# Sum of squares at six norms: one product over eight blocks, or a product over seven and one over the last

### What is the reference?

```python
def rms_norm(x, g):
    xf = x.astype(jnp.float32)
    y = xf * lax.rsqrt(jnp.mean(xf * xf, axis=-1, keepdims=True) + NORM_EPS)
    return (y * g.astype(jnp.float32)).astype(x.dtype)

# first block, twice
    y_l = jnp.concatenate([y_rwkv_l.astype(x.dtype), y_conv_l, y_attn_l], axis=-1) @ w_out
    x = x + gate[:, None, :] * rms_norm(y_l, post_g)

# second block, twice
        x = x + rmsnorm(m, norm_mix_post[layer])
        h = rmsnorm(x, norm_ffn_pre[layer])
        f = swiglu(h, ffn_w_gate[layer], ffn_w_up[layer], ffn_w_down[layer])
        x = x + rmsnorm(f, norm_ffn_post[layer])
```

### Which lines change?

In the last turn of a stage with such a norm, VectorE no longer adds the second output block's squares to `total`. TensorE, behind the last matmul of its last unit and still in the same phase, waits for the seventh addition and multiplies ones with `total` into PW[2], opening the accumulation. The product at the beginning of the next phase takes ones and the ring's second slot, which holds the last block's squares, and closes the accumulation. An fp32 product of the same shape is thereby done twice where it was done once.

```diff
@@ -311,6 +311,8 @@
                             last_mm = pe.matmul(acc, whi[:, u % 2, k, :], rlo[:, k0 + k, s0:s1], start=False, stop=b)
                     last_mm.then_inc(S("w_used"), 1)
             run_turns(pe, st, do)
+            if "after_pe" in st:
+                st["after_pe"](pe)
...
@@ -796,7 +798,7 @@
 
             ring = place_at(f"msq_{name}", [P, 2, TOK], 0)
             total = place_at(f"msum_{name}", [P, TOK], 6 * K1)
-            added = Signal("squares_added", NB)
+            added = Signal("squares_added", NB - 1)
...
@@ -808,6 +810,8 @@
             st = make_stage(ev)
 
             def add(eng, i, o):
+                if isinstance(i, int) and i == st["iters"] - 1 and o == 1:
+                    return
                 w = st["ntok"]
                 eng.wait_ge(S(f"evac_done{o % 2}"), i + (st["o0"] // 2 + 1))
                 eng.tensor_tensor(total[:, 0:w], total[:, 0:w], ring[:, o, 0:w], ALU.add)
@@ -820,7 +824,12 @@
 
             def table(a):
                 a.preload_act_table_set("natural_log_exp_and_others")
-            return st, total, dict(dve=zero, act=table)
+            def all_but_last(e):
+                e.wait_ge(added.sem, added.at(NB - 1))
+                for s0, s1 in SEGS[st["ntok"]]:
+                    e.matmul(PW[2][:, s0:s1], ones, total[:, s0:s1], start=True, stop=False)
+            st["after_pe"] = all_but_last
+            return st, ring[:, 1, :], dict(dve=zero, act=table)
...
@@ -841,7 +850,7 @@
 
             def pe(e):
                 for s0, s1 in segs:
-                    ins = e.matmul(PW[2][:, s0:s1], ones, total[:, s0:s1], start=True, stop=True)
+                    ins = e.matmul(PW[2][:, s0:s1], ones, last[:, s0:s1], start=False, stop=True)
                 ins.then_inc(summed.sem, 1)
...
@@ -935,7 +944,7 @@
                 return ap.rearrange("p (a b) -> p a b", a=2)
 
             def pe(self, e):
-                e.matmul(PW[2][:, 0:SEQ], ones, self.total[:, 0:SEQ], start=True, stop=True).then_inc(self.summed1.sem, 1)
+                e.matmul(PW[2][:, 0:SEQ], ones, self.last[:, 0:SEQ], start=False, stop=True).then_inc(self.summed1.sem, 1)
```

More of the change, by code:

```diff
@@ L829, in norm_buffers, with post_norm @@
                     arena(f"rstd_{name}", [P, TOK], off=o + 9 * K1), arena(f"tmp_{name}", [P, 2, TOK], off=o + 12 * K1))
-        def post_norm(name, m, total, ntok, gcol):
+        def post_norm(name, m, last, ntok, gcol):
             segs = SEGS[ntok]
@@ L916, in build_program, with __init__ @@
         class Ramp:
-            def __init__(self, name, m, total, gpost, gpre, into):
-                self.m, self.total, self.gpost, self.gpre, self.into = m, total, gpost, gpre, into
+            def __init__(self, name, m, last, gpost, gpre, into):
+                self.m, self.last, self.gpost, self.gpre, self.into = m, last, gpost, gpre, into
                 spare = lambda j: xT[:, 2 * j:2 * j + 2, SEQ:TOK]
@@ L2223, in build_program @@
             m = arena(f"m{l}", [P, NB, TOK], off=24 * K1)
-            st, total, zero = squares_beside(f"{l}", m, in_arena,
+            st, last, zero = squares_beside(f"{l}", m, in_arena,
                                              lambda ev: plain(f"wout{l}", t["w_out"][l], 0, 8, n, (hhi, hlo), ev))
@@ L2227, in build_program, with attn2 @@
             if full:
-                before = [post_norm(f"{l}", m, total, n, v(2))]
+                before = [post_norm(f"{l}", m, last, n, v(2))]
         b2 = lambda name, base=0: (lambda b: VC[:, 2, B2ROW[name] + base + b:B2ROW[name] + base + b + 1])
-        def attn2(m, total, gpost):
+        def attn2(m, last, gpost):
             TR, STEPS, HALF = 8, 32, 3
@@ L2270, in attn2 @@
             g0, o0, nu = st["g0"], st["o0"], st["U"]
-            ramp = Ramp("mix0", m, total, gpost, b2("mix_pre"), h2)
+            ramp = Ramp("mix0", m, last, gpost, b2("mix_pre"), h2)
             def evacuated(o):
@@ L2559, in attn2, with ffn @@
             return mhi, mlo
-        def ffn(l, m, total, gpost):
+        def ffn(l, m, last, gpost):
             fhi = place(f"fhi{l}", [P, FB, SEQ], F32R, at=at_mix)
@@ L2566, in ffn @@
             wg, wu, wd = (kview(t[n_][l]) for n_ in ("ffn_w_gate_2", "ffn_w_up_2", "ffn_w_down_2"))
-            ramp = Ramp(f"ffn{l}", m, total, gpost, b2("ffn_pre", 8 * l), (hhi, hlo))
+            ramp = Ramp(f"ffn{l}", m, last, gpost, b2("ffn_pre", 8 * l), (hhi, hlo))
             silu, used = Signal("ffn_silu", FB), Signal("ffn_gated", FB)
@@ L2616, in ffn, with recurrent @@
             in_arena2 = lambda name, shape, off: arena2(name, shape, off=16 * K1 + off)
-            st, total, zero = squares_beside(f"f{l}", m, in_arena2, lambda ev: add_stage(
+            st, last, zero = squares_beside(f"f{l}", m, in_arena2, lambda ev: add_stage(
                 f"down{l}", body, NB // 2, SEQ, (fhi, flo), [("act", ev)] * 2))
             stream_phase(st, before=[zero])
-            return m, total
-        def recurrent(m, total, gpost):
+            return m, last
+        def recurrent(m, last, gpost):
             w = kview(t["rg_w_in_2"][0])
@@ L2643, in recurrent @@
             g0, o0, nu = st["g0"], st["o0"], st["U"]
-            ramp = Ramp("mix1", m, total, gpost, b2("mix_pre", 8), h2)
+            ramp = Ramp("mix1", m, last, gpost, b2("mix_pre", 8), h2)
             def evacuated(o):
@@ L2844, in recurrent @@
             return mhi, mlo
-        mixed = attn2(m, total, lambda b: v(2)(b, 0))
+        mixed = attn2(m, last, lambda b: v(2)(b, 0))
         m0 = arena("mo0", [P, NB, SEQ], off=8 * K1)
-        st, total, zero = squares_beside("b20", m0, in_arena, lambda ev: plain("wout2", t["attn_w_out_2"][0], 0, 8, SEQ,
+        st, last, zero = squares_beside("b20", m0, in_arena, lambda ev: plain("wout2", t["attn_w_out_2"][0], 0, 8, SEQ,
                                                                                mixed, ev))
         stream_phase(st, before=[zero])
-        m, total = ffn(0, m0, total, b2("mix_post"))
-        mixed = recurrent(m, total, b2("ffn_post"))
+        m, last = ffn(0, m0, last, b2("mix_post"))
+        mixed = recurrent(m, last, b2("ffn_post"))
         m1 = arena("mo1", [P, NB, SEQ], off=24 * K1)
-        st, total, zero = squares_beside("b21", m1, in_arena, lambda ev: plain("wout3", t["rg_w_out_2"][0], 0, 8, SEQ,
+        st, last, zero = squares_beside("b21", m1, in_arena, lambda ev: plain("wout3", t["rg_w_out_2"][0], 0, 8, SEQ,
                                                                                mixed, ev))
         stream_phase(st, before=[zero])
-        m, total = ffn(1, m1, total, b2("mix_post", 8))
+        m, last = ffn(1, m1, last, b2("mix_post", 8))
         ffn_gain = b2("ffn_post", 8)
-        last = post_norm("ffn1", m, total, SEQ, lambda b, s: ffn_gain(b))
-        phase("last norm", **{e: last[e] for e in ("pe", "act", "dve")})
+        norm = post_norm("ffn1", m, last, SEQ, lambda b, s: ffn_gain(b))
+        phase("last norm", **{e: norm[e] for e in ("pe", "act", "dve")})
         otok = arena("otok", [P, 4, D])
```

### What did one profiled run look like?

How to read it: one execution, slowest core, us unless ns; L and a number is a source line. 1 busy time by engine, 2 the same in 40 slices (tenths; PEclk the granted TensorE clock), 3 DMA queues, 4 the chain that set the end, 5 groups by cost and what they waited for, 6 DMA issues and landing times. The chain is left out here.

```text
span 2686.0 us, 48219 instructions
## 1 busy us (share of the span) xinstructions
PE 2393.3 (89%) x20006; PEld 1875.8 (70%) x20006; DVE 1354.5 (50%) x2166; ACT 997.3 (37%) x1663; POOL 129.1 (5%) x197
## 2 busy tenths in 40 slices
PE   7998999787969998888888988999998978999996
PEld 5776677677747666677656656788786656788785
DVE  5346544454464653555457763555424654455423
ACT  3234443344343444244445553322223454222221
POOL 0000000331000000143000000000000000000000
PEclk9999999899989999999989998999999998999998
DMA  7711011000102111100131112233333212233331
GB/s 276 256 43 37 27 44 56 18 5 4 47 28 83 40 33 52 54 4 4 43 92 56 55 40 71 65 99 94 92 92 106 63 55 71 74 98 94 90 94 67
DMA packets 299967, 182.53 MB, mean 68 GB/s; under 512 B 5226, under 2 KB 284412, under 8 KB 299660
## 3 DMA queue, kind: packets, MB, share of 16 engines
q1 hardware_dynamic: 286364, 150.50, 19.1%
q10 hardware_dynamic: 12480, 25.17, 2.6%
q0 software_dynamic: 944, 4.27, 0.4%
HBM read 177.80 MB, written 2.12 MB: 67 GB/s over the span
## 5 line engine op out<-in xcount | busy, mean ns | idle before, releaser
L245 DVE TENSOR_TENSOR wlo<-wraw,whi 128x1024 fp32r<-128x1024 f32 (+1 forms) x276 | 333.7, 1209 | 438.3 <-ACT whi L238 419.2
L238 ACT ACTIVATE whi<-wraw 128x1024 fp32r<-128x1024 f32 (+1 forms) x276 | 287.4, 1043 | 269.0 <-PE PW L311 255.8
L397 PE MATMUL PW<-hhi,whi 128*128 128x512 f32 (+1 forms) x880 | 326.8, 371 | 11.1 <-DVEq L2893 7.0
L309 PE MATMUL PW<-hhi,whi 128*128 128x512 f32 (+1 forms) x840 | 322.5, 384 | 8.6 <-DVE wlo L245 8.6
L310 PE MATMUL PW<-hhi,wlo 128*128 128x512 f32 (+1 forms) x840 | 322.3, 384 | 0.0
L311 PE MATMUL PW<-hlo,whi 128*128 128x512 f32 (+1 forms) x840 | 322.1, 383 | 0.0
L398 PE MATMUL PW<-hhi,wlo 128*128 128x512 f32 (+1 forms) x880 | 308.2, 350 | 0.0
L399 PE MATMUL PW<-hlo,whi 128*128 128x512 f32 (+1 forms) x880 | 307.9, 350 | 0.0
L397 PEld LDWEIGHTS PW<-hhi,whi 128*128 128x128 f32 x880 | 169.7, 193 | 57.1 <-issue 23.6
L309 PEld LDWEIGHTS PW<-hhi,whi 128*128 128x128 f32 x840 | 158.8, 189 | 40.6 <-issue 9.5
L398 PEld LDWEIGHTS PW<-hhi,wlo 128*128 128x128 f32 x880 | 170.0, 193 | 22.3 <-issue 3.8
(11 more groups left out here) (424 smaller groups left out, 4349.3 us busy)
## 6 DMA issues: line engine op xcount, KB each, us to landing
wraw<-in_w_in SPq DMA_DIRECT2D x68, 512.0 KB, 3.9
mod_w<-in_mod_w ACTq DMA_DIRECT2D x12, 2048.0 KB, 11.0
wraw<-in_ffn_w_gate SPq DMA_DIRECT2D x44, 512.0 KB, 3.7
wraw<-in_ffn_w_up SPq DMA_DIRECT2D x44, 512.0 KB, 3.7
wraw<-in_ffn_w_down SPq DMA_DIRECT2D x32, 512.0 KB, 3.9
wraw<-in_attn_w_in SPq DMA_DIRECT2D x24, 512.0 KB, 3.8
wraw<-in_w_out SPq DMA_DIRECT2D x16, 512.0 KB, 3.8
wraw<-in_rg_w_in SPq DMA_DIRECT2D x16, 512.0 KB, 4.0
```

The lines of the kernel that those rows point to most:

```text
L238: act.activation(whi[:, slot, 0:kb, :], wraw[:, slot, 0:kb, :], ACT.Copy).then_inc(S("w_hi"), 1)
L245: dve.tensor_tensor(wlo[:, slot, 0:kb, :], wraw[:, slot, 0:kb, :], whi[:, slot, 0:kb, :].bitcast(F32), ALU.subtract).then_inc(S("w_split"), 1)
L309: pe.matmul(acc, whi[:, u % 2, k, :], rhi[:, k0 + k, s0:s1], start=a, stop=False)
L397: e.matmul(acc, whi[:, u % 2, k, :], rhi[:, k0 + k, s0:s1], start=k == 0, stop=False)
```

### How long did it take before?

| | us |
|---|---|
| time, median of 3 runs (2687.25 to 2694.19) | 2689.65 |
| profiled execution, its own time | 2687.84 |
| span in the profile | 2686.0 |
| TensorE matmul busy in the span | 2393.3 (89%) |
| VectorE busy | 1354.5 (50%) |
| ScalarE busy | 997.3 (37%) |
| mean granted TensorE clock | 0.953 |

### What was expected?

The prediction took a chain through VectorE's last addition, not TensorE's throughput, to bound six phase ends. Removing that addition saves 5 x 0.72 + 0.98 = 4.6 us, giving 2685.1 us, range 2681.0 to 2689.5.

### Did it help?

The kernel needs nearly the same time, 0.38% less.

| | before | after |
|---|---|---|
| median, us (8 executions each) | 2689.84 (2679.85 to 2694.19) | 2677.74 (2673.31 to 2685.21) |
| ratio after to before | | 0.9962, 95% interval 0.9946 to 0.9978 |
| span of the profiled execution, us | 2686.0 | 2683.3 |
| mean granted TensorE clock in it | 0.953 | 0.956 |

The change makes the kernel faster by about 10 us (6 to 15 by the interval).

What follows compares the result with a forecast made beforehand.

Steps and rivals of the forecast that it cites:

- the clock's part: At the norm's product at some places: less TensorE idle time ahead may save or cost a few tenths of a us more each.
- the chain of Square, Copy, addition, drain and product: At six phase ends: these steps, with Ln and Exp, set the end, not TensorE's throughput; 4.6 us should go.
- the direct part: Last addition leaves the path to the norm's product: 0.72 us less at five places, about 0.98 us with 768 tokens.
- the handover: At the phase's end: the second product should begin about 0.19 us behind the end of ScalarE's Copy.
- hold the phase's end back by a few tenths: Added product, at 1.37 us, ends about when the Copy's drain is through, so may delay the phase's end by tenths.
- a change within 0.3%: Whole kernel: gain below 0.3% (8.1 us) in nearly every course, so chance of no change within 0.3% is 0.86.
- The rival of a slower kernel: Added product at low clock, about twice 1.37 us, ends phase 0.7 us later; about 2697 us; chance of slower 0.06.

### Why was the prediction wrong?

**Main cause of the measured outcome.** Taking VectorE's last addition out of the chain ahead of the norm makes the kernel faster: with the last block's addition left out and no product put in its place, so that the norm missed seven blocks, the kernel took 0.9955 (0.9940 to 0.9970) of the time before, and the whole change 0.9962 (0.9946 to 0.9978). The added product alone, with all additions kept, gave 1.0007 (0.9992 to 1.0021). Of the 10 us, 5.8 us are the shorter chains themselves, summed over the six norms; the rest of some 4 us lies outside them, and what makes it is argued below and not shown. Nearly all of the gain comes from the five norms with 512 tokens: the change there alone gave 0.9966 (0.9951 to 0.9981), at the first norm alone 0.9999 (0.9984 to 1.0015).

**Where the 9 us of the five norms lie.** A chain is Square, Copy, VectorE's addition and its drain, the product with ones, Ln and Exp. ScalarE executes the same instructions in the same order in all kernels, so two traces can be laid over each other. The stretch from the Ln at 1306.55 us of the trace before (the recurrent read-out) to the Exp at 2662.10 us holds all five norms. The low level is read from the granted clock's records; "chain" is the time from the start of the last Copy to the Ln, summed over the five; "outside" is the stretch without the chains.

| kernel traced | stretch, us | chain, us | outside, us | at 1.2 GHz, us |
|---|---|---|---|---|
| before | 1355.55 | 14.8 | 1340.8 | 124.7 |
| before, second trace | 1351.23 | 14.2 | 1337.0 | 119.9 |
| added product alone | 1351.05 | 13.6 | 1337.4 | 112.6 |
| change at the first norm alone | 1351.51 | 14.2 | 1337.3 | 119.9 |
| change | 1346.89 | 9.5 | 1337.4 | 105.8 |
| change, second trace | 1346.84 | 9.5 | 1337.3 | 105.8 |
| addition left out, no product added | 1339.55 | 9.5 | 1330.0 | 92.2 |
| change at the other five norms alone | 1339.21 | 9.5 | 1329.7 | 88.7 |

The mean of the four with the addition is 1352.3 us, of the four without it 1343.1 us: 9.2 us less, as the times say. Of these, 4.7 us are the chain itself (14.2 to 9.5). The other 4.5 us are outside the chain, and go with 21 us less at the low level of TensorE's clock (119 to 98 us).

This mean hides an uneven split. Outside the chains, the changed kernel's own two traces are as long as three of the four with the addition. The 4.5 us come from the traces of two other kernels (1330.0 and 1329.7 us) and from one long trace of the kernel before (1340.8 us). So the traces show the chain's 4.7 us in every kernel without the addition, and they show that the part outside can differ by 11 us; they do not show that it is shorter in the changed kernel. That there is a rest beyond the chain stands on the timed runs: 10 and 11 us for the change, 12 us without the added product, against 5.8 us of chain, and 9 us at the five norms alone against 4.7. The lower end of the first interval (5.9 us) is at the chain's part, those of the others (6.7, 8.1 and 5.1 us) are above it.

The part outside differs at a few places. The gated layer's pause, told below, makes 1.8 us of the 4.5 in the mean, the recurrent layer 1.3, the norm's phase behind the third projection 1.0, the last gated layer 1.2 (by the long trace of the kernel before alone) and the second layer 0.5. Against it stand 1.4 us ahead of the third projection, where both traces of the changed kernel are 2.7 us longer than the other six. TensorE's pause there is 1.74 to 1.77 us in all of them, but behind it the clock came back 6.8 us later in the changed kernel. The first stretch is of the kernel before, the second of the changed one (length, then PE, PEld, DVE, ACT, POOL busy, PEclk, DMA share, GB/s):

```profile
1619.30:1626.10 6.80, 5.78 (x25) 4.79 (x26) 2.57 (x3) 2.34 (x2) 0.00 (x0) 1.00 0.14 42
1622.80:1629.60 6.80, 5.88 (x14) 4.62 (x15) 2.47 (x3) 2.34 (x2) 0.00 (x0) 0.50 0.16 45
```

The timed runs bear on the clock's part too. Among the 65 timed executions of the kernel before, on three chips, those whose mean granted clock was 0.001 higher took 1.4 to 1.6 us less (the slopes of straight lines through each chip's executions). On one of these chips the clock's mean was 0.9548 before and 0.9604 with the change; by that slope this goes with some 8 us, an estimate and a correlation only, but more than the rest needs.

**How the clock's part arises, at one place.** In the first gated layer TensorE pauses once, for 3.19 us, between the last gate product and the first down product. The pause is the same in both kernels. The first down product in the timeline of the kernel before:

```profile
1933.86 0.79 PE L309 MATMUL PW<-fhi,whi 128*128 128x512 f32 x1 [3.19 <-DVEq L2893]
```

Stretches of the same kernel (length, then PE, PEld, DVE, ACT, POOL busy, PEclk, DMA share, GB/s):

```profile
1701.20:1704.60 3.40, 3.40 (x10) 2.62 (x9) 2.67 (x4) 0.00 (x0) 0.00 (x0) 0.50 0.54 154
1704.60:1930.60 226.00, 226.00 (x997) 186.82 (x996) 114.88 (x142) 54.48 (x62) 0.00 (x0) 1.00 0.33 96
1933.30:1936.70 3.40, 2.84 (x7) 2.27 (x8) 1.60 (x3) 2.34 (x2) 0.00 (x0) 0.50 0.01 2
```

The timeline and the stretches of the changed kernel:

```profile
1938.07 0.50 PE L309 MATMUL PW<-fhi,whi 128*128 128x512 f32 x1 [3.18 <-DVEq L2902]
```

```profile
1704.70:1708.10 3.40, 3.40 (x9) 2.65 (x9) 2.92 (x5) 0.00 (x0) 0.00 (x0) 0.50 0.54 154
1708.10:1934.90 226.80, 226.79 (x1000) 187.41 (x999) 115.24 (x143) 54.42 (x62) 0.00 (x0) 1.00 0.33 95
1934.90:1942.00 7.10, 3.93 (x17) 3.27 (x18) 4.43 (x6) 2.34 (x2) 0.00 (x0) 1.00 0.14 41
```

In both, the clock came back to 2.4 GHz behind the norm (1704.6 and 1708.1 us), and TensorE was busy without a break until the pause. Before, the pause began 226.1 us behind that return, and 2.6 us into it the clock fell to 1.2 GHz (PEclk 0.50), so that the next products ran slowly (0.79 us for the first in its row above, 0.50 us with the change). With the change it began 226.8 us behind, and the clock did not fall. Over the traces:

| kernel traced | from the clock's return to the pause, us | low level behind it, us | time of the same six ScalarE steps, us |
|---|---|---|---|
| before; second trace | 226.10; 226.14 | 3.4; 6.8 | 24.6; 26.2 |
| added product alone | 226.33 | 6.8 | 26.1 |
| first norm alone | 226.17 | 6.8 | 26.2 |
| change; second trace | 226.77; 226.74 | none; 6.8 | 23.3; 25.9 |
| addition left out | 227.00 | none | 23.3 |
| other five alone | 227.07 | none | 23.3 |
| three more additions, TensorE busy | 226.72 | 6.8 | 25.9 |
| three more additions | 227.39 | 3.4 | 24.9 |

So the same pause costs 1.3 to 2.9 us more or nothing, by where it falls against the clock's own timing. Later is not simply better: at 227.39 us, behind the places that cost nothing (227.00 and 227.07), it cost 1.6 us again. With the addition gone the pause fell in the cheap stretch or at its edge, and nothing shows that this was more than luck. That the removal at the five norms causes the saving is shown by the timed runs. That a mere shift against the clock's timing would do the same is argued from these traces; a kernel that only shifts the program was not tried.

On the page "TensorE: Matmul & The Clock Gate", the Trainium skill says (Part 1, "What's actually happening") that the clock gate's timing is free-running and does not restart with a kernel, so that one kernel's transitions differ from run to run. The traces agree: the same pause of 3.18 us in the changed kernel was followed by no low level in one trace and by 6.8 us in the other. In its section "Terms", the same page of the Trainium skill puts the price of the low level at half of its time; by that, 21 us less would give back about 11 us (an estimate from that page). The rest in the traces is 4.5 us in the mean, about a fifth, and between the changed kernel and the second trace of the kernel before it is none with 14 us less at the low level; the measurement decides here: much of the low level lies where the chain and not TensorE sets the pace, as in the 13.7 us behind the third projection, where TensorE was busy for only half of the time. Stretch of the kernel before:

```profile
1667.00:1680.70 13.70, 6.82 (x13) 3.80 (x12) 10.10 (x14) 7.24 (x11) 0.00 (x0) 0.50 0.14 38
```

**The steps, one by one.**

- That the chain of Square, Copy, addition, drain and product bounds the phase's end, and not TensorE's throughput, was right: three more additions at each of the six norms made the kernel 13 us slower, leaving one out made it 12 us faster.
- The size of the direct part was forecast as 0.72 us at five norms and 0.98 us at one. From the Copy's start to the Ln it measured 0.82 us at the fourth and the fifth norm, 0.82 to 1.07 us at the second, 0.82 to 1.22 us at the last, 1.35 to 1.40 us at the third, and 1.08 us at the first layer's: 5.8 us against the second trace of the kernel before and 6.4 us against the first, where 4.6 us were forecast. The first miss is the handover. The forecast gave ScalarE's signal the 0.19 us that VectorE's had taken; the product began 0.09 us behind the Copy's end (754.35 to 754.44 in the first layer, and the same at the other five), where it had been 0.91 us with 512 tokens. The second is the norm's own product at the third norm, slowed by the clock before (1.66 and 1.70 us) and 1.12 us after.
- That the added product might hold the phase's end back by a few tenths was wrong. It takes 1.02 us at the high level (1.37 us were forecast) and ends 0.35 us ahead of the second product, and from the Copy's start to that product it is 0.68 us with it and without it.
- The step that failed is what the forecast put beside the chain: the clock's part, "a few tenths more each", saved or lost, at the place of the product. The kernel gained 10 us where the chains account for 5.8, so the term beside them measured some 4 us. The product itself gave 0.25 to 0.6 us at three norms at most, and that is within the 5.8 and 6.4 us; the differences outside the chains lie at pauses up to hundreds of microseconds behind a norm, as the 2.9 us at the gated layer's. Together with the 1.2 us by which the direct part was put too low, this is more than the 4.1 us that the range went below the forecast. That the 4 us are the clock's is argued and not shown.
- The forecast held a change within 0.3% for nearly certain (0.86). It measured 0.38% (0.22 to 0.54), on either side of that bound.
- The rival of a slower kernel, with the added product at the low level, did not come about: the clock in the product's stretch was 1.00. Its price of twice 1.37 us was also too high, since 1.37 us already held a part at the low level: a norm's product wholly at the low level took 2.08 us (in the kernel with three more additions), at the high level 1.12 us.

**What stays open.** The change at the first norm alone took 1.08 us out of its chain and shows nothing in the time; an effect of under 4 us cannot be read there. Whether the 4 us beyond the chains are the clock's in the changed kernel, and whether they would outlast another edit that shifts the program, was not tested: its own two traces do not show them. Why the removal moves the pause in the gated layer by 0.6 to 0.9 us against the clock's last return was not isolated.

### What carries over to other kernels?

Where an engine's step stands between a result and its use, let the accumulation in PSUM take the last term, and do the product over the rest in the wait: here the extra product was free and 0.8 to 1.4 us left each chain. In a kernel with pauses of TensorE of some 3 us, widen the range of a forecast from the chain: here the time moved by some 4 us beyond the chains' 5.8, and one pause alone cost nothing or up to 2.9 us by where it fell. Judge such a change by alternating runs and several traces aligned by an engine whose instructions are equal in both, and not by the mean granted clock. Look at each trace and not at the mean alone: here two kernels with equal chains and equal times in the runs differed by 7.7 us over one stretch of their traces.

### What did the runs show of the hardware?

- A pause of TensorE of 3.18 us, otherwise equal, was followed in some traces by 3.4 or 6.8 us at 1.2 GHz and in others by none, at a price of 0 to 2.9 us.
- A pause of 1.74 us ahead of the third projection was followed by a return of the clock 6.8 us later in some traces than in others, at a price of 2.7 us.
- The mean granted clock can rise with no gain: 0.959 with TensorE kept at work in a longer chain, and 12 us slower than before.
- ScalarE's drain and signal let the next phase's product begin 0.09 us behind its last instruction, VectorE's 0.18 to 0.19 us.
